# Rebuilding the closing layer norm of a decoder layer: where it is normalised, multiplied and biased

## What was changed

ACT now computes (h - mean) * rstd in one activation, with a scale and a shift per row, and writes it to one of four PSUM buffers. DVE multiplies that by g and writes the result back to the tile in SBUF. POOL adds all 1024 columns of b. POOL works out roots and shifts for four tiles at once, with four small operations per group. There are 16 tiles in flight instead of eight, the multiplication of DVE runs six tiles behind the statistics, the store three tiles behind the normalisation, and all loops are unrolled. Of the lines that are removed, which stand in the listing above, the diff shows only that they are left out.

```diff
--- before.py
+++ after.py
@@ -1345,121 +1345,105 @@
     ctx = ExitStack()
     with ctx:
         m = Memory(nc, ctx)
...
+        SLOTS, GROUP, LAG, STORE_LAG, BANKS = 16, 4, 6, 3, 4
         g, b = keep["ln2_g"], keep["ln2_b"]
         h = m.sb("h_back", [P, SLOTS, D], F32)
...
+        stats = m.sb("c_stats", [P, 2, 2, 6], F32)
+        moments = m.sb("c_moments", [P, TILES, 2], F32)
+        rstd = m.sb("c_rstd", [P, TILES], F32)
+        shift = m.sb("c_shift", [P, TILES], F32)
+        raised = m.sb("c_raised", [P, TILES], F32)
+        minus_half, eps = m.sb("c_minus_half", [P, GROUP], F32), m.sb("c_eps", [P, GROUP], F32)
+        away, minus_one = m.sb("c_away", [P, TILES], F32), m.sb("c_minus_one", [P, GROUP], F32)
+        z = m.ps("c_z", [P, BANKS, D], F32)
+        s = {n: m.sem("c_" + n) for n in "ready halves stats away raised rooted shifted normed scaled biased".split()}
         loaded = [m.sem(f"c_loaded{i}") for i in range(SLOTS)]
         stored = [m.sem(f"c_stored{i}") for i in range(SLOTS)]
...
         block = ctx.enter_context(nc.Block())
...
         @block.sync
         def _(sp):
...
+            for t in range(TILES):
+                if t >= SLOTS:
+                    sp.wait_ge(stored[t % SLOTS], 16 * (t // SLOTS))
+                sp.dma_start(h[:, t % SLOTS, :],
+                             keep["h1_dram"][t * P:(t + 1) * P, :]).then_inc(loaded[t % SLOTS], 16)
         @block.gpsimd
         def _(pool):
             nc.gpsimd.memset(minus_half[:], -0.5).then_inc(s["ready"], 1)
             nc.gpsimd.memset(eps[:], LN_EPS / ALPHA ** 2).then_inc(s["ready"], 1)
...
+            nc.gpsimd.memset(minus_one[:], -1.0).then_inc(s["ready"], 1)
+            pool.wait_ge(s["ready"], 3)
+
+            def root(group):
+                t = slice(group * GROUP, (group + 1) * GROUP)
+                pool.wait_ge(s["stats"], GROUP * (group + 1))
+                nc.gpsimd.tensor_tensor(raised[:, t], moments[:, t, 1], eps[:], ALU.add).then_inc(s["raised"], 1)
+                nc.gpsimd.tensor_tensor(away[:, t], moments[:, t, 0], minus_one[:], ALU.mult).then_inc(s["away"], 1)
+                pool.wait_ge(s["raised"], group + 1)
+                nc.gpsimd.tensor_tensor(rstd[:, t], raised[:, t], minus_half[:], ALU.pow).then_inc(s["rooted"], 1)
+                pool.wait_ge(s["rooted"], group + 1)
+                pool.wait_ge(s["away"], group + 1)
+                nc.gpsimd.tensor_tensor(shift[:, t], away[:, t], rstd[:, t], ALU.mult).then_inc(s["shifted"], 1)
             def add_bias(t):
...
+                pool.wait_ge(s["scaled"], t + 1)
+                out = h[:, t % SLOTS, :]
+                nc.gpsimd.tensor_tensor(out, out, b[:], ALU.add).then_inc(s["biased"], 1)
+
+            root(0)
+            for t in range(TILES):
+                add_bias(t)
+                if t % GROUP == 0 and t // GROUP + 1 < TILES // GROUP:
+                    root(t // GROUP + 1)
         @block.scalar
         def _(act):
...
+            def normalise(t):
+                act.wait_ge(s["shifted"], t // GROUP + 1)
+                if t >= BANKS:
+                    act.wait_ge(s["scaled"], t - BANKS + 1)
+                nc.scalar.activation(z[:, t % BANKS, :], h[:, t % SLOTS, :], ACT.Identity, bias=shift[:, t:t + 1],
+                                     scale=rstd[:, t:t + 1]).then_inc(s["normed"], 1)
             def store(t):
...
+                act.wait_ge(s["biased"], t + 1)
+                act.dma_start(a["out"][t * P:(t + 1) * P, :], h[:, t % SLOTS, :]).then_inc(stored[t % SLOTS], 16)
+
+            for t in range(TILES + STORE_LAG):
+                if t < TILES:
+                    normalise(t)
+                if t >= STORE_LAG:
+                    store(t - STORE_LAG)
             for slot in range(SLOTS):
...
+                act.wait_ge(stored[slot], 16 * (TILES // SLOTS))
         @block.vector
         def _(dve):
...
+            def halves(t):
+                dve.wait_ge(loaded[t % SLOTS], 16 * (t // SLOTS) + 16)
+                if t >= 2:
+                    dve.wait_ge(s["stats"], t - 1)
+                for half in range(2):
+                    nc.vector.bn_stats(stats[:, t % 2, half, :],
+                                       h[:, t % SLOTS, half * BANK:(half + 1) * BANK]).then_inc(s["halves"], 1)
+
+            def scale(t):
+                dve.wait_ge(s["normed"], t + 1)
+                nc.vector.tensor_tensor(h[:, t % SLOTS, :], z[:, t % BANKS, :], g[:], ALU.mult).then_inc(s["scaled"], 1)
+
+            def moments_of(t):
+                dve.wait_ge(s["halves"], 2 * t + 2)
+                nc.vector.bn_aggr(moments[:, t, :], stats[:, t % 2, :, :]).then_inc(s["stats"], 1)
+
+            for t in range(TILES + LAG):
+                if t < TILES:
+                    halves(t)
+                if t >= LAG:
+                    scale(t - LAG)
+                if t < TILES:
+                    moments_of(t)
 def program(nc, a, stop=None):
```

More of the change, by code:

```diff
@@ L1347, in combine @@
         m = Memory(nc, ctx)
-        SLOTS = 8
-        ROUNDS = TILES // SLOTS
+        SLOTS, GROUP, LAG, STORE_LAG, BANKS = 16, 4, 6, 3, 4
         g, b = keep["ln2_g"], keep["ln2_b"]
         h = m.sb("h_back", [P, SLOTS, D], F32)
[L1352 to L1356, removed]
+        stats = m.sb("c_stats", [P, 2, 2, 6], F32)
[7 more added lines that the diff above has]
+        s = {n: m.sem("c_" + n) for n in "ready halves stats away raised rooted shifted normed scaled biased".split()}
         loaded = [m.sem(f"c_loaded{i}") for i in range(SLOTS)]
         stored = [m.sem(f"c_stored{i}") for i in range(SLOTS)]
-        DVE_COLS, POOL_COLS = slice(0, D // 8), slice(D // 8, D)
         block = ctx.enter_context(nc.Block())
-        def tile(i, k):
-            return Tile(i, k, SLOTS)
         @block.sync
         def _(sp):
[L1368 to L1377, removed]
+            for t in range(TILES):
[3 more added lines that the diff above has]
+                             keep["h1_dram"][t * P:(t + 1) * P, :]).then_inc(loaded[t % SLOTS], 16)
         @block.gpsimd
@@ L1382, in _ @@
             nc.gpsimd.memset(eps[:], LN_EPS / ALPHA ** 2).then_inc(s["ready"], 1)
[L1383 to L1391, removed]
@@ L1393, in add_bias @@
-            def add_bias(t):
[L1394 to L1405, removed]
@@ L1406, in _ @@
-            add_bias(tile(ROUNDS - 1, SLOTS - 1))
+            nc.gpsimd.memset(minus_one[:], -1.0).then_inc(s["ready"], 1)
[10 more added lines that the diff above has]
+                nc.gpsimd.tensor_tensor(shift[:, t], away[:, t], rstd[:, t], ALU.mult).then_inc(s["shifted"], 1)
@@ L1408, in _ @@
+            def add_bias(t):
+                pool.wait_ge(s["scaled"], t + 1)
[6 more added lines that the diff above has]
+                    root(t // GROUP + 1)
         @block.scalar
         def _(act):
[L1410 to L1414, removed]
@@ L1416, in store @@
-            def store(t):
[L1417 to L1428, removed]
@@ L1429, in _ @@
-            store(tile(ROUNDS - 1, SLOTS - 1))
+            def normalise(t):
[4 more added lines that the diff above has]
+                                     scale=rstd[:, t:t + 1]).then_inc(s["normed"], 1)
+            def store(t):
+                act.wait_ge(s["biased"], t + 1)
+                act.dma_start(a["out"][t * P:(t + 1) * P, :], h[:, t % SLOTS, :]).then_inc(stored[t % SLOTS], 16)
@@ L1430, in _ @@
+            for t in range(TILES + STORE_LAG):
[3 more added lines that the diff above has]
+                    store(t - STORE_LAG)
             for slot in range(SLOTS):
-                act.wait_ge(stored[slot], 16 * ROUNDS)
+                act.wait_ge(stored[slot], 16 * (TILES // SLOTS))
         @block.vector
         def _(dve):
[L1435 to L1462, removed]
+            def halves(t):
[5 more added lines that the diff above has]
+                                       h[:, t % SLOTS, half * BANK:(half + 1) * BANK]).then_inc(s["halves"], 1)
```

## The computation

```python
def layer_norm(x, g, b):
    xf = x.astype(jnp.float32)
    mu = jnp.mean(xf, axis=-1, keepdims=True)
    var = jnp.mean(jnp.square(xf - mu), axis=-1, keepdims=True)
    return ((xf - mu) * lax.rsqrt(var + LN_EPS) * g.astype(jnp.float32) + b.astype(jnp.float32)).astype(x.dtype)

def reference(...):
    ...
    for l in range(DEPTH):
        mix = token_mixer(h, ...)
        h = layer_norm(ALPHA * h + mix, ln1_g[l], ln1_b[l])
        y = hierarchical_moe(h.reshape(-1, D_MODEL), ...).reshape(h.shape)
        h = layer_norm(ALPHA * h + y, ln2_g[l], ln2_b[l])
    return h[:, N_META:]
```

## Where the time went without the edit

| what | before |
|---|---|
| median of three executions | 3038.04 us |
| the profiled execution: its span | 3034.5 us |
| first load of `combine` issued | at 2903.40 us |
| first DVE statistics | at 2906.72 us |
| first bias addition of POOL begins | at 2912.96 us |
| last bias addition of POOL ends | at 3029.18 us |
| bias additions of POOL (128x896), L1396 | 32, mean 2080 ns |
| DVE subtract and multiply (128x1024), L1450 | 32, mean 1944 ns; the first one 1.28 us |
| DVE statistics of half a tile, L1446 and L1447 | 32 each, mean 681 and 670 ns |
| first small operation of POOL's root, L1387 | 32, mean 1144 ns; 0.20 us at 2911.31 us |
| DVE aggregate, L1448 | 32, mean 209 ns |
| ACT scaling, L1413 | 32, mean 1148 ns |
| busy from 2920 to 2940 us | DVE 19.09, ACT 6.08, POOL 19.55 of 20.00 us |
| DMA in the same stretch | busy share 0.83, 279 GB/s |

### Its profile

One profiled execution on the slowest core, in us unless ns is written; L12 is line 12 of the kernel. 1 busy time (PEld: TensorE's weight loads), 2 busy tenths in 40 slices (PEclk: granted clock), 3 DMA queues, 4 the chain that ended last, 5 costly groups with the idle time before them and its releaser, 6 DMA issues. The chain is left out here.

```text
span 3034.5 us, 45536 instructions
## 1 busy us (share of the span) xinstructions
PE 2725.4 (90%) x15218; PEld 1443.1 (48%) x15503; DVE 1337.1 (44%) x1815; ACT 799.5 (26%) x1106; POOL 1199.1 (40%) x1031
## 2 busy tenths in 40 slices
PE   5999999999999999993599999999999999899900
PEld 2555555555555555551344444444444444444400
DVE  6555445555445555546723312332321332332168
ACT  3222122222122222110033333333333333233322
POOL 0111111111111111113366655655655666665569
PEclk9999999999999999995699999999999999999955
DMA  6010001110001110005167656776655676766466
GB/s 248 29 42 35 32 37 41 41 41 35 35 35 41 41 41 35 34 15 222 29 204 251 219 151 196 225 219 181 207 169 166 206 232 190 248 210 170 135 214 242
DMA packets 144543, 390.21 MB, mean 129 GB/s; under 512 B 15873, under 2 KB 18289, under 8 KB 143489
## 3 DMA queue, kind: packets, MB, share of 16 engines
q1 hardware_dynamic: 114336, 287.85, 26.5%
q0 software_dynamic: 25568, 85.20, 12.2%
q10 hardware_dynamic: 4608, 16.78, 1.4%
HBM read 296.45 MB, written 93.34 MB: 128 GB/s over the span
## 5 line engine op out<-in xcount | busy, mean ns | idle before, releaser
L838 DVE TENSOR_TENSOR w_low<-raw 128x4096 bf16<-128x4096 f32 x93 | 413.6, 4449 | 944.9 <-DMA raw<-in_w_down 487.5
L1286 PE MATMUL ebank<-w_low,x_t 128*128 x1262 | 476.8, 378 | 2.8 <-issue 0.2
L1285 PE MATMUL ebank<-raw,x_t 128*128 x1223 | 474.2, 388 | 2.4
L1287 PE MATMUL ebank<-raw,x_t 128*128 x1226 | 475.6, 388 | 0.1
L666 PE MATMUL bank<-w_in,h_t 128*128 128x512 f16 x1024 | 389.1, 380 | 5.1 <-issue 0.2
L350 POOL TENSOR_TENSOR rstd<-moments,eps 128x1 f32<-128x1 f32 x65 | 12.4, 191 | 938.5 <-DVE moments L503 938.5
L665 PE MATMUL bank<-w_in,h_t 128*128 128x512 bf16 x930 | 353.5, 380 | 7.0 <-DMA router_b_sb<-in_re_b 7.0
L1199 POOL TENSOR_TENSOR hid<-silu_g,up 128x512 f32<-128x512 f32 x79 | 167.4, 2119 | 267.8 <-issue 254.1
L668 PE MATMUL bank<-w_in,h_t 128*128 128x512 bf16 x1024 | 241.9, 379 | 0.0
L1286 PE MATMUL ebank<-w_low,hid_t 128*128 x632 | 238.3, 377 | 2.5
L1285 PE MATMUL ebank<-raw,hid_t 128*128 x594 | 229.7, 387 | 4.5 <-ACT hid_t L1223 2.0
(11 more groups left out here) (214 smaller groups left out, 4106.5 us busy)
## 6 DMA issues: line engine op xcount, KB each, us to landing
raw<-in_w_gate SPq DMA_DIRECT2D x32, 2048.0 KB
raw<-in_w_up SPq DMA_DIRECT2D x32, 2048.0 KB
raw<-in_w_down SPq DMA_DIRECT2D x32, 2048.0 KB, 11.2
x_in<-in_x SPq DMA_DIRECT2D x32, 512.0 KB, 3.2
h_dram<-stage SPq DMA_DIRECT2D x32, 512.0 KB, 2.6
parts_dram<-stage SPq DMA_DIRECT2D x32, 512.0 KB, 2.6
h_back<-h_dram SPq DMA_DIRECT2D x32, 512.0 KB, 4.0
out<-h_back ACTq DMA_DIRECT2D x32, 512.0 KB, 3.4
```

The source lines that it names most:

```text
L838: engine.tensor_tensor(w["lo"][:, at:at + PART], w["raw"][:, at:at + PART], w["hi"][:, 2 * at + 1:2 * (at + PART):2], ALU.subtract).then_i ...
L1285: nc.tensor.matmul(dst, lhs(0, k), hi(k), start=k == 0, stop=False)
L1286: nc.tensor.matmul(dst, lhs(0, k), lo(k), start=False, stop=False)
L1287: ins = nc.tensor.matmul(dst, lhs(1, k), hi(k), start=False, stop=k == kts - 1)
```

## Measured

Faster: a run takes 0.97% less time than it did.

The new kernel takes 3009.66 us (median of four executions, 3008.95 to 3011.58) against 3039.53 us for the kernel before on the same chip: a ratio of 0.9903, 95% interval 0.9889 to 0.9917. That is 29.9 us less. The spans of the two profiled executions differ by 27.6 us; four executions of the kernel before spread over 6.4 us, from 3034.94 to 3041.30.

The account below looks back on a forecast made before the run. The last stage was taken as bound by POOL and DVE delaying each other, 3.80 us per tile. First addition at 2918.5, 90 us of periods and a 5.3 us tail gave 3014; from the 3038 median, 3017.5 us, between 3009 and 3029.

Parts of the forecast that it names:

- the two engines holding each other up: Last stage: DVE's product and POOL's additions delay each other, leaving the period serial on POOL, 3.80 us per tile.
- the product from PSUM: DVE's multiplication in the last stage, reading one SBUF operand: 1.22 us for 1024 columns, without contention from POOL.
- the new pace: Last stage after the change: POOL 2.83 us per tile, DVE about 2.8, DMA 371 GB/s against 382 at full share.
- the first bias addition: Start of POOL's additions in the last stage: later, at about 2918.5 us against 2913.
- Seven tiles of statistics: DVE's work before its first product in the last stage, 7 x 1.5 us, delaying POOL's first addition.
- the sum: Whole kernel: first addition at about 2918.5 us, 31 periods plus 2.4, 90 us, and the tail, giving 3014 us.
- The addition: POOL's bias addition in the last stage, grown from 896 to 1024 columns: 2.38 us per tile.
- The group of roots: POOL's power and three small operations for four tiles in the last stage: some 1.8 us, or 0.45 per tile.
- a tail of 5.3 us: End of the kernel, after the last bias addition: 5.3 us, the same as before the change.
- The strongest way to the other side: Last stage: POOL blocks DVE's PSUM product all the same, 3.93 us per tile, about 3047 us; slower had chance 0.06.

## Afterwards

### Why the prediction was right in its cause, and short in the size of the gain

**The main cause.** In the kernel before, DVE's product with g read two operands from SBUF. Started beside POOL's bias addition, it ended only 1.08 us after that addition (2.02 us instead of 1.28), and POOL's next small addition ended only with the product (1.18 us instead of 0.20), so each tile cost 3.80 us. In the new kernel the product reads the normalised tile from PSUM, takes 1.21 us whatever POOL does beside it, and a tile costs 2.69 us. Two runs show that this is the cause. With only the normalised tile's buffer put in SBUF instead of PSUM, the new kernel took 3039.3 us, a ratio of 1.0004 (0.9995 to 1.0014) to the kernel before. With only g and DVE's 128 columns of the bias moved into PSUM, the kernel before took 3015.22 us instead of 3039.61, which is 24.4 us of the 29.9 that the change brings.

The Trainium skill's page "SBUF — State Buffer", section "Who interferes with whom", states that a DVE instruction with two SBUF inputs contends with a POOL instruction that reads SBUF, and that one with at most one SBUF input, outside the two-port modes, does not. These runs agree: 2103 against 1213 ns for the same product with its input in SBUF or in PSUM. The section also says that the order of issue decides who waits, and the traces show both orders: DVE's 128 columns took 1.86 us when they started behind POOL's addition, and POOL's small addition 1.18 us when it started behind DVE's product.

**What was said and how it stands.**

- That the stage was bound by the two engines holding each other up, 2.08 + 1.18 + 0.55 us per tile: right, by the two runs above.
- That the product from PSUM would take 1.22 us and not be held up: right, 1.21 us.
- That POOL would set the new pace and the DMA queues would be close to their limit without setting it: right. POOL waited only 3.4 us for products; DMA moved 371 to 381 GB/s at a share of 0.98 to 1.00 in the two busiest stretches of 20 us. It was closer than the forecast had it: at 2.69 us per tile the stage asks for 390 GB/s, and only the loads' head start covered the rest. DVE, put at 2.8 us per tile and so nearly level with POOL, had more room: its products started every 2.39 us in the first half of the stage.
- That the first bias addition would begin later, at about 2918.5 us instead of 2913: right, 2918.87, and in part by luck. Seven tiles of statistics were put at 1.5 us each, 10.5 us. They took 1.40 us each, and a wait of 0.88 us for a load, which the sum did not have, made it 10.6.
- That POOL would need 2.83 us per tile: too much, the first of two mis-sized terms. The addition was put at 2.38 us and starts every 2.31. The group of roots was put at 1.8 us and takes 1.56 from start to start (0.16 + 0.15 + 0.98 + 0.07 + 0.20). It also comes up only seven times behind the first addition, where 31 shares of a quarter were counted. The 31 steps took 82.6 us, not 87.7: 5.1 us.
- That a tail of 5.3 us follows the last addition, as before: wrong, and the second mis-sized term, by an error in reading the trace. The 5.3 us were counted from 3029.18 us, where the last addition of the kernel before begins, so the sum held that addition twice. The true tail is 3.2 us before and 3.1 after, which leaves 2.2 us too much. The chain of waits puts that last addition under POOL's sequencer (3029.18 us, 2.08 us long) and not under its line, so the one before it reads as the last.

The two terms are 7.3 us; less 0.4 us for the later first addition, that is within 0.2 us the difference of 7.1 us between the 3014 us that the sum gave for the span and the 3006.9 measured. The median, 3009.66 us, is 7.8 us below the forecast of 3017.5 (the other 0.7 us is the distance from span to median, taken as 3.5 us and measured as 2.8), and only 0.7 us above the lower end of the stated range, 3009 to 3029 us. The gain was put at 20.5 us and is 27.6 us between the profiled executions and 29.9 us between the medians.

- The strongest way to the other side, that the product from PSUM is blocked all the same (3.93 us per tile, 3047 us), did not happen. By the sum's own terms it should have read about 3051 us, 31 x 1.1 = 34 us above 3017.5. Its mechanism is the one seen with that buffer in SBUF, and there a tile took 3.68 us and the kernel 3039.3 us.

**What the rest of the change does.** The grouping of the roots is no side issue: with the product from PSUM but the roots tile by tile, the new kernel took 3030.18 us, a ratio of 0.9973 (0.9962 to 0.9985) to the kernel before, since POOL then spends 3.37 us per tile. Eight tiles in flight are too few for the lead of six tiles that DVE's statistics have over its products: with eight instead of 16 the kernel took 3091.36 us, slower than the kernel before. The parts don't add up to the whole; the time goes by whichever engine is the slowest, DVE with 3.06 us per tile when only the operands are moved, POOL with 2.69 in the full change. What took DVE from 3.06 us per tile to under POOL's 2.69 is argued, not shown: it no longer adds a share of the bias, and the product now stands between the statistics and their aggregate. The longer lead, the move of DVE's share of the bias to POOL, the normalisation in one step on ACT, the later stores and the unrolled loops were not tried alone.

### What to carry to other kernels

When an operation of DVE and one of POOL run side by side and each is longer than when alone, look at how many operands DVE reads from SBUF before moving work between them; two constants copied into PSUM once, the 1024 columns of g and 128 columns of b, brought 24.4 us here with no new schedule. Move all of them: with only the large one moved, the wait went to a 128-column operation ahead of the next tile's work, and the kernel became 25 us slower. When the hold-up is gone, the small operations of the engine that then sets the pace cost their full length, so group them, and check that the buffers in flight cover the lead that the new order needs.

### What the runs showed of the hardware that was not expected

- A wait for the other engine doesn't scale with the operation that waits. An addition of 128 columns on DVE took 1.86 us with both operands in SBUF and 0.28 us with one in PSUM, both started some 0.4 us behind the start of the same 2.08 us addition of POOL.
- POOL's power on 128x4 took 1.03 us and on 128x1 0.55 us, while its small additions and products took 0.20 and 0.19 us. Grouping by four thus saves three quarters of the small operations but only about half of the power.
- DVE's statistics, with a single SBUF operand, kept their length beside POOL's additions in all of these kernels: 655 to 687 ns for 512 columns.
